# Seams between the stages of a two-block fp32 network: first chunks in pairs, second slab's parts made inside the norm, activation table named ahead, matmuls without a reader

### Which function is being tuned?

```
x = x + mixers(rms_norm(x)) @ w_out            # stage mix, then wout
x = x + relu(rms_norm(x) @ w1)**2 @ w2         # stage ffn (1024 -> 4096 -> 1024)
# second block; each norm is scaled and shifted by values from a condition vector
x = x + g * (conformer_conv(norm(x)))          # stage conv, then cout
x = x + g * (relu(norm(x) @ w1)**2 @ w2)       # stage m0
x = x + g * (hgrn2(norm(x)))                   # stage hgrn, then hout
x = x + g * (relu(norm(x) @ w1)**2 @ w2)       # stage m1
out = rms_norm(x)                              # final
```

### Which lines change?

Five edits, in the diff below.

1. `pe_pair` steps two generators of `pe_project` in turn. The first two chunks of mix, ffn, conv, m0, hgrn and m1, and of wout and cout through `pe_out`, are issued side by side: three matmuls of chunk 0, three of chunk 1 for the same k, then the next k. hout, whose first four chunks are begun earlier (`begun`), is not touched.
2. For the five stages in `FIRST` the split of the second slab is made in two halves of 4 k each inside the norm: on ACT the first ahead of the Ln and the second behind the second `hh`, on DVE the first ahead of the wait for R and the second behind the last `hl`. `act_slab` and `dve_slab` leave out what was made so. The semaphore `whi` now counts two for each slab.
3. `load_table` is split off `Engine.act` and called for Ln at nine places ahead of a norm or a sum of squares: the start of the program, ahead of `act_out` in wout and cout, behind the Silu of `act_ffn`, behind conv's loop, behind the last Sigmoid of hgrn, and ahead of `act_out_late`.
4. `pe_row_sum` issues six float32 matmuls of the matrix of ones with the first 384 columns of constants into bank 7 behind the row sum of the five stages in `FIRST`; nothing reads them.
5. In hgrn the two products of the first pair (`g` steps) follow the pair, where the first had stood between the two chunks.

```diff
+    def load_table(self, func):
         want = TABLES.get(func)
         if want and self.table != want:
             self.table = want
             self.e.preload_act_table_set(want)
+    def act(self, out, in_, func, **kw):
+        self.load_table(func)
...
-    out = [x for c in range(3) for t in chunk(c, 1) for x in t]
+    out = [x for turns in zip(chunk(0, 8), chunk(1, 8)) for t in turns for x in t]
+    out += [x for t in chunk(2, 1) for x in t]
...
-    out = [x for w in range(5) for t in project(0)[8 * w:8 * w + 8] + [[("g", 0, w)]] for x in t]
+    out = [x for turns in zip(project(0)[0:8], project(0)[8:16]) for t in turns for x in t] + [("g", 0, 0), ("g", 0, 1)]
+    out += [x for w in range(2, 5) for t in project(0)[8 * w:8 * w + 8] + [[("g", 0, w)]] for x in t]
...
+FIRST = {"ffn": ("ffn1", 0), "conv": ("cin", 0), "m0": ("m01", 0), "hgrn": ("hin", 0), "m1": ("m11", 0)}
...
+    P.early = {name: P.split_pos[P.index[slab]] + 1 for name, slab in FIRST.items()}
...
+def pe_pair(a, b):
+    for _ in zip(a, b):
+        pass
...                                                     # pe_row_sum
+    if name in FIRST:
+        b, before = P.banks.claim(("idle", name), 7, readers=0, told=False)
+        pe.wait_ge(Z.evac[b], before)
+        for _ in range(6):
+            pe.e.matmul(P.PS[b][:, 0:384], P.ones, P.con[:, :], start=True, stop=True)
...                                                     # pe_out
-        else:
+        elif c == 0:
+            pe_pair(*(pe_project(pe, P, (name, m), (name, 0), m, need, order=order, parts=8) for m in range(2)))
+        elif c > 1:
             pe_whole(pe, P, (name, c), (name, c // 2), c % 2, need, order=order)
...                                                     # pe_ffn
-    for s in FFN_STEPS:
+    pe_pair(*(pe_project(pe, P, (name, "up", m), (name + "1", 0), m, normed(P, name), parts=8) for m in range(2)))
+    for s in FFN_STEPS[1:]:
...                                                     # pe_conv
-    pair(0)
+    pe_pair(*(pe_project(pe, P, (k, 0), ("cin", 0), m, normed(P, "conv"), parts=8) for m, k in enumerate(("ca", "cb"))))
...                                                     # act_split; dve_split likewise
-def act_split(act, P, p):
+def act_split(act, P, p, part=None):
+    k = slice(0, 8) if part is None else slice(4 * part, 4 * part + 4)
-    act.act(P.WH[p % NSPLIT][:, :, :], P.raw[n % NRAW][:, :, :], ACT.Copy).then_inc(Z.whi, 1)
+    act.act(P.WH[p % NSPLIT][:, k, :], P.raw[n % NRAW][:, k, :], ACT.Copy).then_inc(Z.whi, 2 if part is None else 1)
...                                                     # act_norm
+    if name in P.early:
+        act_split(act, P, P.early[name], 0)
     act_row_rsqrt(act, P, name)
     for c in range(KC):
...
+        if c == 1 and name in P.early:
+            act_split(act, P, P.early[name], 1)
...                                                     # act_ffn, behind the Silu
+    act.load_table(ACT.Ln)
     for s in FFN_STEPS:
...                                                     # act_hgrn, step ("h", 7, 4, 7)
+                if h == 7:
+                    act.load_table(ACT.Ln)
...                                                     # dve_norm
+    if name in P.early:
+        dve_split(dve, P, P.early[name], 0)
     dve.wait_ge(Z.rs, RS[name])
...
     low(7)
+    if name in P.early:
+        dve_split(dve, P, P.early[name], 1)
```

More of the change, by code:

```diff
@@ L129, in settle @@
         self.wait_ge(self.own, self.n)
-    def act(self, out, in_, func, **kw):
+    def load_table(self, func):
         want = TABLES.get(func)
@@ L1048, in act_split @@
         act.wait_ge(*P.spent[p - NSPLIT])
-    act.act(P.WH[p % NSPLIT][:, :, :], P.raw[n % NRAW][:, :, :], ACT.Copy).then_inc(Z.whi, 1)
+    act.act(P.WH[p % NSPLIT][:, k, :], P.raw[n % NRAW][:, k, :], ACT.Copy).then_inc(Z.whi, 2 if part is None else 1)
 def act_slab(act, P, slab):
-    act_split(act, P, P.split_pos[P.index[slab]] + 1)
+    p = P.split_pos[P.index[slab]] + 1
+    if p not in P.early.values():
+        act_split(act, P, p)
 def act_copy(act, P, key, dst, part=slice(0, 128), cols=slice(0, 512)):
@@ L1554, in dve_split @@
     k = slice(0, 8) if part is None else slice(4 * part, 4 * part + 4)
-    dve.wait_ge(Z.whi, p + 1)
+    dve.wait_ge(Z.whi, 2 * p + (1 if part == 0 else 2))
     t = dve.e.tensor_tensor(P.WL[p % NSPLIT][:, k, :], P.raw[n % NRAW][:, k, :], P.WH[p % NSPLIT][:, k, :].bitcast(F32),
@@ L1559, in dve_split, with dve_slab @@
         t.then_inc(Z.wlo, 1)
-def dve_slab(dve, P, slab):
-    dve_split(dve, P, P.split_pos[P.index[slab]] + 1)
+def dve_slab(dve, P, slab, part=None):
+    p = P.split_pos[P.index[slab]] + 1
+    if p not in P.early.values():
+        dve_split(dve, P, p, part)
 def dve_sum_squares(dve, P, name, c):
@@ L1974, in dve_hgrn @@
             if q == 3:
-                dve_split(dve, P, P.split_pos[P.index["hin", c // 2]] + 1, c % 2)
+                dve_slab(dve, P, ("hin", c // 2), c % 2)
         elif kind == "g":
```

### What did one profiled run look like?

One profiled execution on the slowest core, in us unless ns is written; L12 is line 12 of the kernel. 1 busy time (PEld: TensorE's weight loads), 2 busy tenths in 40 slices (PEclk: granted clock), 3 DMA queues, 4 the chain that ended last, 5 costly groups with the idle time before them and its releaser, 6 DMA issues.

```text
span 2369.3 us, 22135 instructions
## 1 busy us (share of the span) xinstructions
PE 2132.8 (90%) x8858; PEld 1608.8 (68%) x8858; DVE 1261.5 (53%) x1852; ACT 842.3 (36%) x1117; POOL 127.4 (5%) x112
## 2 busy tenths in 40 slices
PE   5888788988999997877899999989999977999997
PEld 3355455676888884553678888867777755888886
DVE  4222244336665547997475655466566545443433
ACT  4345324434232234323442332343343334322322
POOL 0000000000000003664000000000000000000000
PEclk8898767589999999888999999999999997999999
DMA  5011201013454521110235454311211201222220
GB/s 196 32 58 36 71 18 36 1 59 117 189 206 184 208 94 36 54 37 35 71 119 210 186 198 184 106 62 54 71 54 54 72 18 53 107 89 107 89 89 36
DMA packets 33470, 219.03 MB, mean 92 GB/s; under 512 B 3732, under 2 KB 4532, under 8 KB 7896
## 3 DMA queue, kind: packets, MB, share of 16 engines
q1 hardware_dynamic: 33368, 217.62, 24.9%
HBM read 215.50 MB, written 2.11 MB: 92 GB/s over the span
## 4 chain that ended last, share of the span: by engine, by line
PE 76%; DVE 14%; ACT 7%; issue 3%; DMA 0%; SPq 0%; DVEq 0%; ACTq 0%
PE ps L563 21%; PE ps L565 20%; PE ps L564 20%; DVE cy L1902 6%; PE ps L770 2%; ACT L135 2%; PE ps L746 2%; PE ps L958 2%; DVE nrm_sq L1591 1%; PE ps L991 1%; PE ps L753 1%; ACT R L136 1%; DVE hl L1585 1%; PE ps L783 1%; PE ps L979 1%
## 5 line engine op out<-in xcount | busy, mean ns | idle before, releaser
L563 PE MATMUL ps<-hh,wh 128*128 128x512 f32 x1576 | 658.7, 418 | 108.5 <-DVE cu L1892 30.2
L564 PE MATMUL ps<-hl,wh 128*128 128x512 f32 x1576 | 632.8, 402 | 0.0
L565 PE MATMUL ps<-hh,wl 128*128 128x512 f32 x1576 | 631.4, 401 | 0.0
L563 PEld LDWEIGHTS ps<-hh,wh 128*128 128x128 f32 x1576 | 306.2, 194 | 230.8 <-issue 91.5
L1556 DVE TENSOR_TENSOR wl<-raw,wh 128x2048 fp32r<-128x2048 f32 (+1 forms) x167 | 339.7, 2034 | 148.1 <-ACT wh L136 148.0
L136 ACT ACTIVATE wh<-raw 128x2048 fp32r<-128x2048 f32 x147 | 280.6, 1909 | 307.6 <-PE ps L565 225.5
L565 PEld LDWEIGHTS ps<-hh,wl 128*128 128x128 f32 x1576 | 306.1, 194 | 68.7 <-issue 0.6
L564 PEld LDWEIGHTS ps<-hl,wh 128*128 128x128 f32 x1576 | 307.3, 195 | 59.6 <-issue 2.2
L1606 DVE SCALAR_TENSOR_TENSOR xT<-ps,mod,xT 128x512 f32<-128x512 f32 x80 | 59.9, 749 | 167.4 <-PE ps L565 167.0
L1902 DVE SCALAR_TENSOR_TENSOR cy<-cu,vec,cy 128x512 f32<-128x512 f32 x124 | 144.1, 1162 | 4.4
L135 ACT ACT_TABLE_LOAD x57 | 73.1, 1283 | 76.1 <-PE ps L783 22.0
(11 more groups left out here) (300 smaller groups left out, 2548.6 us busy)
## 6 DMA issues: line engine op xcount, KB each, us to landing
raw<-in_m SPq DMA_DIRECT2D x64, 1024.0 KB, 4.9
raw<-in_ada SPq DMA_DIRECT2D x48, 1024.0 KB, 4.8
raw<-in_ffn SPq DMA_DIRECT2D x32, 1024.0 KB, 6.9
raw<-in_hin SPq DMA_DIRECT2D x20, 1024.0 KB, 4.8
raw<-in_win SPq DMA_DIRECT2D x11, 1024.0 KB, 4.8
raw<-in_cin SPq DMA_DIRECT2D x8, 1024.0 KB, 4.8
raw<-in_cw SPq DMA_DIRECT2D x4, 1024.0 KB, 4.8
raw<-in_wout SPq DMA_DIRECT2D x4, 1024.0 KB, 4.8
```

What stands on the lines that cost most here:

```text
L563: pe.e.matmul(out, wh[:, k, c], xh(k), start=i == 0, stop=False)
L564: pe.e.matmul(out, wh[:, k, c], xl(k), start=False, stop=False)
L565: t = pe.e.matmul(out, wl[:, k, c], xh(k), start=False, stop=i == KC - 1)
```

### How fast was the old version?

| | us |
|---|---|
| runs of the kernel before | 2371.32, 2367.82, 2374.31 (median 2371.32) |
| the profiled execution | 2371.11 |
| its span, first to last instruction | 2369.3 |
| PE busy | 2132.8 (90%) |
| DVE busy | 1261.5 (53%) |
| ACT busy | 842.3 (36%) |
| POOL busy | 127.4 (5%) |

### Faster or slower?

Change in run time: -1.5%.

The changed kernel takes 2333.8 us (median of four runs, 2333.1 to 2339.0), the kernel before 2372.0 in the same session (2367.8 to 2374.3): a ratio of 0.985, 95% interval 0.983 to 0.987, 1.5% faster. The forecast was 2341 with a range from 2334 to 2351, so the measurement lies at the range's lower end, 0.2 us under it. The profiled execution took 2333.1 us. Its span of 2331.4 us is 38.0 us shorter than the span before, against 30.0 forecast.

A forecast was written before the change was run, and what follows sets the result against it. PE bounds the kernel, busy 90% of the span, so savings count only where it idles or runs slowly; stage gains summed to 30.0 us, 2371.1 to 2341.1 us, overall range 2334 to 2351 (the forecast's own 2335 to 2348).

The forecast's parts named there:

- The terms that the forecast's own range names: Bounds of mix, -0.4 and +1.1; half split on the path, up to +5.3; tails of ffn, m0, hgrn, 1 us each.
- Rival C: Alternating banks keep PE at the low clock through the pairs: about 30 us lost, 2402 us; chance 0.04 in full.
- The load of Ln: Each load moved ahead saves 1.28 us at eight norms; two come back behind the Silu of ffn and m0.
- The unread matmuls: In five stages they take 3.9 to 5.1 us, delay nothing, leave a 0.1 to 1.3 us gap, keep full clock.
- rival A: The unread matmuls don't hold the clock, first ten matmuls of a pair slow: 6 us lost, 2347 us; chance 0.12.
- The pair: Two chunks side by side, 48 matmuls at full clock, take 10.92 us; PE ends later than DVE by a little.
- ffn, m0, hgrn: Chunk 2 comes earlier: 4.0 us each in ffn and m0, waiting for Relu, and 3.7 in hgrn.
- cout: Variance's load goes, another stays ahead of act_out; chunk 2 follows chunk 0's addition, at 1144.1 instead of 1146.23: 2.1 us.
- wout: All low parts are there, so the pair wins nothing, and chunk 0's later completion loses 0.35 us.
- mix: No unread matmuls, so first ten matmuls slow; pair takes 13.0 us, chunk 2 at 38.5 instead of 41.82: 3.3 us.
- B: Clock falls behind the pair in new idle stretches of ffn, m0, hgrn: 6.3 us lost, 2347 us; chance 0.05.
- D: Raw slabs load too late for ffn and m0, which use them 4 us earlier: 8 us lost, 2349 us; chance 0.03.

The follow-up runs named there:

- e4: The changed kernel with one copy of a 128x512 PSUM tile, read by nobody, ahead of the first norm's Ln on ACT; 2337.3 us, ratio 0.987.
- e6: The kernel before with only the Ln table loads moved ahead at all nine places; 2356.7 us, ratio 0.996.
- e9: The changed kernel with more Ln and Sigmoid loads and hlb moved, no pair in wout, and six unread matmuls in mix; 2328.5 us.
- e1: The changed kernel without the six unread matmuls in all five stages; 2342.0 us, ratio to before 0.989.
- e2: The changed kernel with mix's first two chunks one after the other again; 2340.7 us, ratio 0.988.
- e8: The changed kernel without the early split, slab 1 split behind the norm again; 2353.6 us, ratio 0.995.
- e3: The kernel before with only mix's pair and the Ln table loaded at the program's start; 2362.7 us, ratio 0.998.
- e7: The kernel before with only the pairs and hgrn's products behind its pair; 2365.8 us, ratio 0.998.
- e12: e9 plus one unread matmul ahead of each of mix's last twenty attention jobs, and four and seven in two later waits; 2315.9 us.
- e10: e9 plus two unread matmuls ahead of the scores of each of mix's last twenty attention jobs; 2324.0 us.

### Why was the prediction right, and where it was off?

**What bounds the kernel.** Right. The seams were PE standing still behind ACT and DVE, then running at DVE's pace and at the low clock, and what was taken off there came off the span nearly one for one. One reading was wrong: the waits on `hl` L1585 are not the longest. The list of waits of the kernel before also has one of 7.8 us at hout, which the change does not touch:

```profile
PE ps L563 <- DVE hl L2033: 20.0, 7, 7.8
```

**The number.** Without the middle of mix the two profiles differ by 29.5 us, forecast 30.0; that is the part that was understood. That the medians came out 38.2 us apart, at the lower end of the range, was luck. The sum put the middle of mix at nothing and gave it no spread, though executions of one order differ there by 9.5 us. The terms that the forecast's own range names reach from 2337.7 to 2350.5 us and not from 2335 to 2348, so none of them comes down to 2333.8. Measured later, the kernel before had medians of 2367.1 to 2370.0 us instead of 2372.0, and e4, the changed kernel with one copy more, stood 30.3 us below it. Rival C's own terms make some 34 us, 2405 instead of 2402; nothing hangs on that.

**The load of Ln, 1.28 us each.** Right, and shown alone by e6 (1.28, 1.28 and 1.31). That the load behind the Silu would put its 1.28 back into ffn and m0 is right too: there it stands right ahead of Relu (541.57 above), and e9, which moves it, wins 1.3 and 1.4.

**The unread matmuls.** Right: 4.03 us for the twelve instructions, at the lower end of the 3.9 to 5.1, gap 1.1 to 1.3 us, first matmul at 0.47. e1 bears out rival A as a price: 4.2 us, where 6 had been worked out. conv and m1 lose 1.2 and 1.1 instead of 2.1, since their pairs follow DVE, as the next point shows.

**The pair.** The step that was mis-sized. The sum let every pair run at PE's 10.92 us, and took the pace of DVE from ffn, whose last two low parts take 1.47 us. With a shift a low part is a longer instruction, and the pairs of conv, m0, hgrn and m1 follow DVE. In m1, DVE and then PE:

```profile
1975.13 0.75 DVE L1628 SCALAR_TENSOR_TENSOR hl<-nrm_sq,mod,hh 128x512 fp32r<-128x512 f32 x1
...
1976.58 1.63 DVE L1628 SCALAR_TENSOR_TENSOR hl<-nrm_sq,mod,hh 128x512 fp32r<-128x512 f32 x2
```

```profile
1968.77 0.47 PE L574 MATMUL ps<-hh,wh 128*128 128x512 f32 x1 [1.27 <-DVE hl L1628]
...
1980.03 0.39 PE L576 MATMUL ps<-hh,wl 128*128 128x512 f32 x1
```

A low part comes every 1.45 us, and PE needs 1.37 by the sum for the six matmuls that follow it. The pair takes 11.26 us from the start of its first matmul to the start of its last, 11.49 with the time to a next start. That is 0.57 us more than 10.92. ffn's pair, with no wait in it, takes 11.15 the same way, since its matmuls follow each other in 0.232 us and not 0.2275; so 0.23 of the 0.57 is that, and 0.34 the pace of DVE. Together they account for the 0.45 by which m1 and the 0.4 by which conv fell short. In m0 and hgrn a Relu or Sigmoid comes later still and hides it.

**ffn, m0, hgrn.** Right to 0.3 us, with the waits that the steps named: Relu behind the load, and the product behind `hlb`'s Sigmoid (1.82 us of idleness ahead of hgrn's chunk 2).

**cout.** 1.4 instead of 2.1. Inside cout, up to chunk 2, 0.8 us were won as forecast. From conv's chunk 2 to cout's first matmul it was 0.75 (204.36 to 203.61 us) instead of the 1.28 of the load; what was missed is that the sums ahead of cout's norm now run at the low clock. PE's first sum there, before and after:

```profile
1108.43 1.68 PE L904 MATMUL ps<-cy,con 128*128 128x512 f32 x2 [3.23 <-DVE cy L1911]
```

```profile
1086.19 2.08 PE L930 MATMUL ps<-cy,con 128*128 128x512 f32 x2 [4.77 <-DVE cy L1958]
```

PE waited longer, 4.77 instead of 3.23 us, and came back slower: 0.4 of the missing 0.5 us lie between this sum and the next.

**wout.** The loss of 0.35 is 0.4: with the pair 44.94 to 45.06 us (e2, e4, e8), without it 44.58 and 44.59 (e3, e6). The 0.7 that the two profiles show as won there is again clock, at wout's first matmuls.

**mix.** Chunk 2 came at 38.32, forecast 38.5. That the rest of mix would only be shifted was right as to its order and wrong as to its time: the profile before, against which the sum was made, happened to hold a long one.

**The rivals.** A is excluded as an event and measured as a price (e1). B happened, at one place and for nothing: conv's chunk 2 came back at the low clock behind the same 2.75 us of idleness that had kept it before.

```profile
903.43 0.79 PE L574 MATMUL ps<-hh,wh 128*128 128x512 f32 x1 [2.75 <-DVE cu L1939]
```

Nothing was lost by it: from there to m0's row sum it took 251.86 us, against 252.30 in e8, whose chunk 2 came at 0.49 us behind the same 2.75. But the argument against B, that 2.75 us are harmless, was wrong: e7 lost the clock behind 2.04 us, and conv behind 2.75. C is excluded: in the pair of ffn 47 pitches take 541.85 - 530.93 = 10.92 us, 0.232 each, though the bank changes every third matmul. The Trainium skill, "TensorE: Matmul & The Clock Gate", section "A second HAM failure mode: psum-queue depth-cycling", describes a loss in a kernel that cycles through banks; it is not seen here. D is excluded by ffn's and m0's unchanged stretches between (337.3 and 337.4 us before and after).

**Do the edits add up?** Behind mix, from ffn's row sum to the last matmul of PE, the whole change gives 24.0 us. Alone, the pairs give 0.65 (e7) and the tables 5.9 (e6); taken out of the whole, the unread matmuls cost 4.2 (e1) and the early split 19.9 (e8). The pair is worth little without the early split, whose loss costs 19.9 us; an early split without the pair was not run. The prediction summed by stage and not by edit, so it did not need the edits to add up.

### What carries over to other kernels?

Cost a seam by the one thing that is late last in it, and walk it again after each edit: here a pair without the early split only moved PE's wait behind itself, where it also cost the clock. Where a kernel's matmuls are broken by waits, take several profiles of the unchanged kernel before believing one of them, and compare the stretches that the change does not touch: here they moved by as much as 9.5 us by themselves. Unread matmuls in a wait are worth trying wherever a busy PE shows a granted clock of 0.50; in this kernel 31 such calls in mix took 12.6 us off by the medians of e9 and e12, more than the six moves of e9 had (2333.8 to 2328.5). With two in each job they ate most of what the clock gave back (e10).
